# Sums of squares by column groups over strided tokens, turned to token partitions by VectorE's 32x32 transposes

### What does this kernel compute?

```python
def rms_norm(x, g):
    y = xf * lax.rsqrt(jnp.mean(xf * xf, axis=-1, keepdims=True) + EPS)
    return (y * g.astype(jnp.float32)).astype(x.dtype)
...
cq = rms_norm(h @ w_dq, q_norm)
q = rms_norm((cq @ w_uq).reshape(B, T, N_HEADS, QK_DIM), q_hn)
ckv = rms_norm(kv[..., :KV_LORA], kv_norm)
k = rms_norm(jnp.concatenate([k_nope, k_pe], axis=-1), k_hn)
s = jnp.einsum('bqhd,bkhd->bhqk', qblk, k).astype(jnp.float32) * scale
```

### What was edited?

The head sums are taken by four column groups, where group g has the 32 tokens 32g to 32g+31 of each tile of 128, read with a stride, for queries and keys side by side in one PSUM tile (160 + 192 columns). ScalarE's copy `HROW` and TensorE's three transposes (`hst`, with its PSUM tile) go; VectorE transposes the PSUM tile in blocks of 32x32 into SBUF at the start of `head_norm`, and that read releases the tile. `stat` and `kpstat` take their sums in the same form, and the norms have the same transpose on VectorE and one more dependent instruction.

```diff
-    o += [("hsum", 0), ("hst", 0), ("s", 0, 0), ("rk", 0), ("s", 0, 1)]
+    o += [("hsum", 0), ("s", 0, 0), ("rk", 0), ("s", 0, 1)]
...
         o += [("pt", h, t) for t in range(3, QT)] + [("ma", h, 0)] * rows
-        if more:
-            o += [("hst", h + 1)]
         o += [("o", h, 0)]
...
+            def quarters(rows, g):
+                return rows.rearrange("p (t g c) -> p t g c", g=GROUPS, c=COLG)[:, :, g, :]
             def stat(n, before=0, after=0):
...
-                for t in range(QT):
-                    ins = mm(ps[:, 0, t:t + 1], SUM[:, t * P:(t + 1) * P], ONES[:, 0:1], start=True, stop=True)
+                for g in range(GROUPS):
+                    ins = mm(ps[COLG * g:COLG * (g + 1), 0, 0:QT * COLG], ONES[:, 0:COLG], quarters(SUM[:], g), start=True, stop=True)
...
-                for t in range(NKT):
-                    ins = mm(ps[:, 0, t:t + 1], KPSQ[0:ROPE, t * P:(t + 1) * P], ONES[0:ROPE, 0:1], start=True, stop=True)
+                for g in range(GROUPS):
+                    ins = mm(ps[COLG * g:COLG * (g + 1), 0, 0:NKT * COLG], ONES[0:ROPE, 0:COLG], quarters(KPSQ[0:ROPE, :], g),
+                             start=True, stop=True)
...
-                out = [ps[COLG * g:COLG * (g + 1), 0, 0:3 * P] for g in range(GROUPS)]
-                q = (slice(0, 3 * P), slice(2 * P, TOK))
-                for g in range(2):
-                    mm(out[g], ONES[:, 0:COLG], QSQ[:, q[g]], start=True, stop=False)
-                for g in range(2):
-                    mm(out[2 + g], ONES[:, 0:COLG], KSQ[:, 3 * P * g:3 * P * (g + 1)], start=True, stop=True)
-                for g in range(2):
-                    ins = mm(out[g], ONES[lo:hi, 0:COLG], PESQ[lo:hi, q[g]], start=False, stop=True)
-                ins.then_inc(mm_done, 1)
-
-            def head_stat(h):
-
-                ps = begin(("hst", h))
-                was_read(pe, ("hsum", h))
-                for i in range(3):
-                    ins = tr(ps[:, 0, i * P:(i + 1) * P], HROW[:, i * P:(i + 1) * P], EYE[:])
+                rows = [ps[COLG * g:COLG * (g + 1), 0, :] for g in range(GROUPS)]
+                nq, nk = QT * COLG, NKT * COLG
+                for g in range(GROUPS):
+                    mm(rows[g][:, 0:nq], ONES[:, 0:COLG], quarters(QSQ[:], g), start=True, stop=False)
+                for g in range(GROUPS):
+                    mm(rows[g][:, 0:nq], ONES[lo:hi, 0:COLG], quarters(PESQ[lo:hi, :], g), start=False, stop=True)
+                for g in range(GROUPS):
+                    ins = mm(rows[g][:, nq:nq + nk], ONES[:, 0:COLG], quarters(KSQ[:], g), start=True, stop=True)
                 ins.then_inc(mm_done, 1)
...
-            def sum_rows(h):
-                n = ("hsum", h)
-                filled(act, n)
-                A(HROW[:], tile2(n)[:, 0, 0:3 * P], ACT.Copy).then_inc(free_of(n), 1)
...
+            def turned(n, tiles):
+                V.transpose(STURN[:, 0:tiles, :].rearrange("p t c -> p (t c)"), tile2(n)[:, 0, 0:tiles * COLG]).then_inc(free_of(n), 1)
+                was_read(dve, n)
             def norm(n, dim):
                 filled(dve, ("stat", n))
                 s = ("stat", n)
-                V.tensor_scalar(RS[:, 0, 0:QT], tile2(s)[:, 0, 0:QT], 1.0 / dim, EPS, ALU.mult, ALU.add).then_inc(free_of(s), 1)
-                was_read(dve, s)
+                turned(s, QT)
+                link(V.tensor_scalar(RS[:, 0, 0:QT], STURN[:, 0:QT, 0], 1.0 / dim, EPS, ALU.mult, ALU.add))
...
-                n = ("hst", h)
+                n = ("hsum", h)
                 filled(dve, n)
-                V.tensor_tensor(by_group(HST[:]), sums, by_group(KPSS[:]), ALU.add).then_inc(free_of(n), 1)
+                V.transpose(HTURN[:].rearrange("p t c -> p (t c)"), tile2(n)[:, 0, 0:(QT + NKT) * COLG]).then_inc(free_of(n), 1)
                 was_read(dve, n)
-                link(V.scalar_tensor_tensor(out=RS[:, 0, :], in0=HST[:], scalar=1.0 / QK, in1=EPSV, op0=ALU.mult, op1=ALU.add))
-                rsqrt(12)
+                both = slice(0, QT + NKT)
+                link(V.tensor_tensor(HST[:, both], HTURN[:, :, 0], KPSS[:, both], ALU.add))
+                link(V.scalar_tensor_tensor(out=RS[:, 0, both], in0=HST[:, both], scalar=1.0 / QK, in1=EPSV[:, both], op0=ALU.mult, op1=ALU.add))
+                rsqrt(QT + NKT)
```

More of the change, by code:

```diff
@@ L297, in program @@
         KSQ = sb("KSQ", [P, KEYS], R_T[0])
-        HROW = sb("HROW", [P, 3 * P], R_T[0])
+        HTURN = sb("HTURN", [P, QT + NKT, COLG], R_T[0])
         VT = sb("VT", [P, KEYS], R_T[6])
@@ L321, in program @@
         DIAGN = sb("DIAGN", [P, QT, P], R_T[4])
+        STURN = sb("STURN", [P, NKT, COLG], R_T[4])
         DIAGK = [sb(f"DIAGK{t}", [P, P], (R_RAW + UNIT * 4 + 1536 * 4, R_T[0] + KEYS * 4)[t // 4] + t % 4 * P * 4) for t in range(NKT)]
@@ L1243, in _ @@
             head_sums(0)
-            head_stat(0)
             for h in range(HEADS):
@@ L1272, in _ @@
                     modulate(h, 0)
-                if more:
-                    head_stat(h + 1)
                 was_read(pe, ("v", h))
@@ L1706, in _ @@
             values(0)
-            sum_rows(0)
             spread_copy(("rk", 0), RK, NKT)
@@ L1712, in _ @@
                     act.wait_ge(sem("nb_ready"), QT * h + t + 1)
-                    A(p, p, ACT.Exp, bias=NB8[:, t:t + 1], scale=RQ[h % 2][:, t + t // 3:t + t // 3 + 1],
+                    A(p, p, ACT.Exp, bias=NB8[:, t:t + 1], scale=RQ[h % 2][:, t:t + 1],
                       accum_out=SUM8[:, t:t + 1]).then_inc(sem("exp_done"), 1)
@@ L1730, in _ @@
                         round_output(0)
-                    if t == 2 and h + 1 < HEADS:
-                        sum_rows(h + 1)
                     if t == 3 and h + 1 == HEADS:
@@ L2512, in _ @@
             filled(dve, "kpstat")
-            V.tensor_copy(KPSS[:, 6:12], tile2("kpstat")[:, 0, 0:NKT]).then_inc(free_of("kpstat"), 1)
-            was_read(dve, "kpstat")
+            turned("kpstat", NKT)
+            link(V.tensor_copy(KPSS[:, QT:QT + NKT], STURN[:, :, 0]))
             V.tensor_scalar(KPSQ[:], KPRAW[:], VT2[:, V2["gk_pe"]:V2["gk_pe"] + 1], None, ALU.mult).then_inc(sem("kpg_ready"), 1)
@@ L2535, in query_eps @@
                 filled(dve, n)
-                V.tensor_scalar(EPSV[:, 0:3], tile2(n)[:, 0, 0:3], EPS / QL, EPS * EPS, ALU.mult, ALU.add)
-                V.tensor_scalar(EPSV[:, 3:6], tile2(n)[:, 0, 2:QT], EPS / QL, EPS * EPS, ALU.mult, ALU.add).then_inc(free_of(n), 1)
+                turned(n, QT)
+                link(V.tensor_scalar(EPSV[:, 0:QT], STURN[:, 0:QT, 0], EPS / QL, EPS * EPS, ALU.mult, ALU.add))
             def queries(h):
@@ L2582, in head_norm @@
             def head_norm(h):
-                n = ("hst", h)
+                n = ("hsum", h)
                 filled(dve, n)
-                sums = tile2(n)[:, 0, 0:3 * P].rearrange("p (i g c) -> p g i c", i=3, g=GROUPS)[:, :, :, 0]
-                by_group = lambda r: r.rearrange("p (g i) -> p g i", g=GROUPS)
-                V.tensor_tensor(by_group(HST[:]), sums, by_group(KPSS[:]), ALU.add).then_inc(free_of(n), 1)
+                V.transpose(HTURN[:].rearrange("p t c -> p (t c)"), tile2(n)[:, 0, 0:(QT + NKT) * COLG]).then_inc(free_of(n), 1)
                 was_read(dve, n)
-                link(V.scalar_tensor_tensor(out=RS[:, 0, :], in0=HST[:], scalar=1.0 / QK, in1=EPSV, op0=ALU.mult, op1=ALU.add))
-                rsqrt(12)
+                both = slice(0, QT + NKT)
+                link(V.tensor_tensor(HST[:, both], HTURN[:, :, 0], KPSS[:, both], ALU.add))
+                link(V.scalar_tensor_tensor(out=RS[:, 0, both], in0=HST[:, both], scalar=1.0 / QK, in1=EPSV[:, both], op0=ALU.mult, op1=ALU.add))
+                rsqrt(QT + NKT)
                 for t in range(NKT):
-                    V.tensor_scalar(DIAGK[t][:], EYE[:], RS[:, 1, 6 + t:7 + t], None, ALU.mult).then_inc(sem("diag_ready"), 1)
-                link(V.tensor_scalar(RQ[h % 2][:], RS[:, 1, 0:6], QK ** -0.5, None, ALU.mult))
+                    V.tensor_scalar(DIAGK[t][:], EYE[:], RS[:, 1, QT + t:QT + t + 1], None, ALU.mult).then_inc(sem("diag_ready"), 1)
+                link(V.tensor_scalar(RQ[h % 2][:, 0:QT], RS[:, 1, 0:QT], QK ** -0.5, None, ALU.mult))
             def query_root(h, t):
-                c = t if t < 3 else t + 1
-                return RQ[h % 2][:, c:c + 1]
+                return RQ[h % 2][:, t:t + 1]
             def values(h):
```

### What did one profiled run look like?

How to read it: one execution, slowest core, us unless ns; L and a number is a source line. 1 busy time by engine, 2 the same in 40 slices (tenths; PEclk the granted TensorE clock), 3 DMA queues, 4 the chain that set the end, 5 groups by cost and what they waited for, 6 DMA issues and landing times.

```text
span 1573.2 us, 26565 instructions
## 1 busy us (share of the span) xinstructions
PE 1545.1 (98%) x10799; PEld 1495.2 (95%) x10799; DVE 1100.0 (70%) x1888; ACT 747.7 (48%) x1244; POOL 287.9 (18%) x344
## 2 busy tenths in 40 slices
PE   8999999999999999999999999999999999999998
PEld 6988888899999999999999999989999999999998
DVE  5556777766877845666468989997688468568553
ACT  4445555653544423442345766676365335335332
POOL 0011111000056534453253122221000000000000
PEclk9999999999999999999999999999999999999999
DMA  9322332132254534443433288875203222222222
GB/s 331 106 82 88 107 97 89 36 121 81 82 166 150 167 102 134 154 155 111 133 119 101 71 171 176 184 153 131 81 28 94 94 76 79 87 81 75 89 67 80
DMA packets 142465, 178.14 MB, mean 113 GB/s; under 512 B 13025, under 2 KB 121257, under 8 KB 141320
## 3 DMA queue, kind: packets, MB, share of 16 engines
q1 hardware_dynamic: 120128, 109.68, 22.0%
q0 software_dynamic: 21888, 66.66, 17.0%
q10 hardware_dynamic: 328, 0.10, 0.0%
HBM read 148.93 MB, written 2.79 MB: 96 GB/s over the span
## 4 chain that ended last, share of the span: by engine, by line
PE 80%; DVE 12%; ACT 3%; DMA 2%; issue 2%; POOL 0%; DVEq 0%; ACTq 0%; POOLq 0%
PE PS L773 20%; PE PS L775 19%; PE PS L778 19%; PE PS L854 5%; PE PS L856 5%; PE PS L855 5%; DVE YACC L2853 5%; DMA ZACC<-ZTAP 2%; PE PS L1174 1%; PE PS L927 1%; PE PS L1185 1%; DVE PTL L2674 1%; DVE TMP L2268 1%; DVE GP L2817 1%; PE PS L1137 0%
## 5 line engine op out<-in xcount | busy, mean ns | idle before, releaser
L773 PE MATMUL PS<-HH,WH 128*128 128x320 f32 (+1 forms) x1168 | 269.5, 312 | 2.8 <-DVE HL L2279 2.0
L775 PE MATMUL PS<-HL,WH 128*128 128x320 f32 (+1 forms) x1168 | 266.1, 309 | 0.0
L778 PE MATMUL PS<-HH,WL 128*128 128x320 f32 (+1 forms) x1168 | 265.3, 308 | 0.0
L2405 DVE SCALAR_TENSOR_TENSOR X<-PS,MODV,X 128x128 f32<-128x128 f32 (+2 forms) x216 | 81.6, 434 | 183.7 <-PE PS L778 183.7
L773 PEld LDWEIGHTS PS<-HH,WH 128*128 128x128 f32 x1168 | 194.6, 188 | 5.9 <-issue 2.1
L775 PEld LDWEIGHTS PS<-HL,WH 128*128 128x128 f32 x1168 | 196.0, 188 | 0.0
L778 PEld LDWEIGHTS PS<-HH,WL 128*128 128x128 f32 x1168 | 195.8, 188 | 0.0
L2088 DVE TENSOR_TENSOR WL<-RAW,WH 128x2048 fp32r<-128x2048 f32 (+2 forms) x56 | 127.7, 2280 | 64.0 <-ACT WH L1492 63.8
L773 PE MATMUL PS<-HIDH,WH 128*128 128x320 f32 x704 | 162.4, 311 | 0.9 <-DVE HIDL L2337 0.9
L1856 ACT ACTIVATE BGW<-BGW,SC 128x512 f32<-128x512 f32 x112 | 80.8, 723 | 172.0 <-DVE BGACC L2227 120.7
L695 POOL TENSOR_TENSOR BGACC<-BGACC,BGW 128x512 f32<-128x512 f32 x97 | 132.7, 1369 | 158.4 <-ACT BGW L1856 157.3
(11 more groups left out here) (406 smaller groups left out, 3221.3 us busy)
## 6 DMA issues: line engine op xcount, KB each, us to landing
BGW<-in_w_mod POOLq DMA_DIRECT2D x112, 256.0 KB, 3.0
RAW<-in_ffn_w_gate SPq DMA_DIRECT2D x22, 1024.0 KB, 5.4
RAW<-in_ffn_w_up SPq DMA_DIRECT2D x22, 1024.0 KB, 5.4
MODA<-in_w_mod POOLq DMA_DIRECT2D x48, 256.0 KB, 4.1
RAW<-in_ffn_w_down SPq DMA_DIRECT2D x16, 768.0 KB, 4.6
RAW<-in_ffn_w_down SPq DMA_DIRECT2D x8, 1024.0 KB, 5.1
RAW<-in_conv_w_pw SPq DMA_DIRECT2D x16, 512.0 KB, 5.3
WL<-RAW POOLq DMA_DIRECT2D x8, 1024.0 KB, 9.8
```

What stands on the lines that cost most here:

```text
L773: mm(o, wh, xh, start=first, stop=False)
L775: mm(o, wh, xl, start=False, stop=False)
L778: ins = mm(o, wl, xh, start=False, stop=last)
L2405: ins = V.scalar_tensor_tensor(out=X[:, m, t:t + b - a], in0=tile2(n)[:, bank, a:b], scalar=g, in1=X[:, m, t:t + b - a], op0=ALU.mult, op1 ...
```

### How fast was the old version?

| what | value |
|---|---|
| time, median of 3 runs | 1576.32 us (1574.65 to 1578.91) |
| the profiled execution: its own time / span | 1575.14 us / 1573.2 us |
| PE busy | 1545.1 us (98% of the span) |
| PEld busy | 1495.2 us (95%) |
| DVE busy | 1100.0 us (70%) |
| ACT busy | 747.7 us (48%) |
| chain that ended last | PE 80%, DVE 12%, ACT 3%, DMA 2%, issue 2% |
| mean granted TensorE clock | 0.997 |

### What was predicted before the run?

TensorE, busy 98% of the span, was taken to bound the kernel where the change acts. The terms 3 x (3.1 + 1.7) + 1 - 5 gave about +10 us, so 1586 us, range 1577 to 1593.

### Faster or slower?

New time over old: 1.0118, so slower.

| | before | with the change |
|---|---|---|
| time, median (range), 4 runs each | 1576.59 us (1574.65 to 1578.91) | 1595.12 us (1594.34 to 1596.32) |
| ratio, 95% interval | | 1.0118 (1.01 to 1.0135) |
| span of the profiled execution | 1573.2 us | 1594.5 us |
| PE busy | 1545.1 us | 1545.3 us |
| DVE busy / ACT busy | 1100.0 / 747.7 us | 1105.3 / 744.2 us |

What follows compares the result with a forecast made beforehand.

Steps and rivals of the forecast that it cites:

- Its direction: Whole kernel: slower at a chance of 0.74, within 0.3% 0.14, faster by over 0.3% 0.12.
- a wait for the sums' tile: Even heads 2, 4, 6: modulation product waits until VectorE frees the tile near 167.1; values end 3.1 us later.
- the saving of 5 us outside the head loop: Five norms and rotary key sums, as four concurrent short matmuls: about 0.8 us saved per norm, 1 us for the keys.
- the price of the even heads: Heads 2, 4 and 6: 3.1 us of later work plus 1.7 us of lower clock each, 3 x (3.1 + 1.7).
- the fallen clock: After TensorE idles about 5 us in an even head, granted clock falls as to 0.50 before, costing an estimated 1.7 us.
- head 7: Last odd head: no term of its own; odd heads were given a wait of about 0.3 us at the first weighted product.
- the wait in odd heads: First weighted product of odd heads: a similar wait for the tile of about 0.3 us; the sum has + 1.
- the other side: Head loop: VectorE's norm comes early enough, the wait vanishes, all 11 us stay, 1565.5 us; faster by over 0.3% 0.12.
- the norms: Outside the head loop: sums of five norms and rotary keys get shorter on TensorE, 5 us saved.
- the head sums: In the head loop: 512 columns instead of 768 save 0.5 us a head, three dropped transposes 0.3 us; 6 us.

### Why was the prediction wrong, and where it was right?

The main cause of the slowdown of 18.5 us is that the head sums' PSUM tile is released late. Before, ScalarE copied the sums out of PSUM at once; with the change, VectorE releases the tile with its transpose, at the start of the head norm, behind the rotation and the low parts of the probabilities and rotary queries. TensorE's fixed order of four tiles comes round to that tile earlier. TensorE waits 5.0 us for it in heads 2, 4 and 6 and 2.0 us in head 7, and the granted clock falls to 0.50 in or right after each of these waits. With VectorE's transpose moved ahead of the rotation, and all else of the change kept, the kernel took 1570.8 us. With the kernel before changed in nothing but that VectorE releases the tile at the head norm, it took 1597.5 us.

The prediction said 1586 us, 1577 to 1593, and the measured 1595.1 us lie beyond. Its direction held, and so did its main mechanism, a wait for the sums' tile ahead of the modulation product with a fallen clock behind it. Three steps failed: the saving of 5 us outside the head loop (1.1 us measured, alone in the kernel before), the price of the even heads (14.4 us, measured 18.3, with the fallen clock as the larger half of the excess), and head 7, which was not in the sum (2.4 us). Point by point:

- **The wait was foreseen almost to the tenth.** The prediction found from the tile order that the modulation product of every even head meets the sums' tile again, and read from VectorE's timeline when the tile would be free: 167.1 us, and the product started at 167.39. It said 5.0 us from the product to the values (0.9 and 4.1); in the changed kernel with 19 filler matmuls put into each wait of the even heads (1590.1 us), which held the clock up, it was 5.00 in all three. With the clock held the values came 3.5 us later than before in the head, where it had 3.1.
- **The fallen clock was sized too small.** It was priced at 1.7 us a head, by the one such stretch that the old trace had, at the start of the attention. That stretch lasted 3.4 us (110.9 to 114.3), and what stood before it was no single wait: TensorE waited 0.94 us until 108.17 and 0.84 us until 109.75, and was busy from then on, where the prediction had it idle to 111. Behind the waits of 5.0 us the work done at 0.50 took 4.5, 6.4 and 4.5 us. With filler matmuls in the wait the three heads took 7.1 us less from the product to the values (2.04, 2.97 and 2.05) instead of 5.1. All three even heads together came out 18.3 us longer (5.75, 6.38 and 6.14), where the prediction had 14.4: 2.0 us of the difference are the clock, 1.1 the later values, and 0.9 came after the values.
- **Head 7 was missing from the sum.** The prediction took the wait in odd heads as 0.3 us at the first weighted product, 1 us in all, and heads 1, 3 and 5 did lose 1.1 us together. But head 7 (307.07 to 324.61 us before) has no modulation product, so the sums' tile comes round one place later, at the second weighted product, and VectorE has the split of an earlier head's output to do ahead of its norm. The wait there was 2.01 us (0.49 before), the clock fell to 0.50 as well, and the stretch took 19.97 us against 17.54: 2.4 us.
- **The saving outside the head loop failed as a step.** The prediction had 0.8 us for each of five norms and 1 us for the rotary keys, 5 us in all. On TensorE a norm's sums did go from 1.2 us to 0.5, but with this part alone in the kernel before, the time fell by 1.1 us, from 1576.1 to 1574.9 (ratio 0.9989, interval 0.9979 to 0.9999). Ahead of the attention 2.0 us were kept. Of the three norms between the later stages, one saved nothing, because TensorE then waited 0.48 us for VectorE's diagonals, and the convolution stage took about 2 us back; that its taps waited 1.1 us longer for DMA sums accounts for a part of this, and the remainder is not traced. The step took a saving on the busiest engine as one of the kernel, without asking which chain bounds each stage. In the trace of the change as made the first head started only 0.5 us earlier. The kernel with filler matmuls has the same code up to there, and in its trace the first head started 1.65 us earlier than before: the mean granted clock from 103 to 127 us was 0.93 in it, as in the kernel before, and 0.86 in the trace of the change. So 1.1 us of this belong to the single execution, and single traces settle the start to about 1 us only. In both TensorE waited 2.4 us there for the rotary queries' DMA (0.9 before).
- **The rest adds up.** Over the profiled spans: 18.3 us (even heads), 1.1 (heads 1, 3, 5) and 2.4 (head 7), less the 0.5 us of the start, are 21.3 us, which is the difference of the spans; behind the attention nothing was won or lost. By the medians it is 18.5 us; which of the terms are smaller in the median execution, the single traces don't show. The sum of the prediction was 14.4 + 1 - 5 = 10.
- **The way to the other side was real.** The prediction named it: if VectorE's norm came early enough, the wait would vanish. With the transpose moved ahead it did, and the kernel took 5 us less than before, not the 11 us that the prediction had put there. The terms that were too large are the norms (5 us, measured 1.1) and the head sums (6 us, measured about 4, the difference of 1574.9 and 1570.8). Of the head sums' part the three even heads kept only 0.3 us each, as TensorE then waited 0.5 us for VectorE's diagonals of the keys.

On the clock, the Trainium skill ("TensorE: Matmul & The Clock Gate", section "Why this matters for your kernels") says that an idle gap between bursts of matmuls can put TensorE back to its lower clock. The trace agrees, with 0.50 granted for about 4.5 us of work after a wait of 5.0 us, and here also after one of 2.0 us. On the layout, the Trainium skill ("VectorE: DVE Perf Modes", section "The three transpose paths") says that VectorE's transpose works in separate blocks of 32x32 only. The sums are laid out in four column groups to fit it. No run here tries a larger block; the transpose of 352 columns out of PSUM took 0.54 to 0.55 us.

### What carries over to other kernels?

When a buffer is handed round in a fixed order, the price of a change is not only how long its reader works but where the release stands in the reader's own order. Before giving a release from an engine that is idle to one that is busy, write down who takes the same buffer next and what the new owner still has to do before it. If the new reader is right for the work, move the read ahead to the point where the data is ready and leave the arithmetic on it where it was; here that turned a loss of 18.5 us into a gain of 5. Add to every new idle stretch of TensorE what the clock costs behind it, and count a saving on the busiest engine only for stages in which no other chain is close behind.

### What did the runs show of the hardware?

- A wait of 2.0 us was followed by a granted clock of 0.50 (332.3 to 334.0 us). In the stretch of 2.3 us that held it, TensorE was busy 0.29 us. In heads 1, 3 and 5 waits of 1.34 us were followed by a clock of 1.00.
- The fallen clock cost 2.0 to 3.0 us per event after waits of the same 5.0 us (7.04, 7.97 and 7.05 us for work that takes 5.00 at the full clock), with 4.5, 6.4 and 4.5 us of the work at 0.50.
- Up to the first head, two kernels of the same code there (the change as made, and the one with filler matmuls) started that head at 125.80 and 124.67 us, with a mean granted clock of 0.86 and 0.93 from 103 to 127 us. A difference of 1 us there between two single traces need not come from a change.
- Filler matmuls in the wait (4.29 us of 128x128 ones) kept the clock at 1.00 even though 0.76 us of idle time remained, and they took nothing from the engines at work beside them: the transpose that ends the wait started 9.19 us after the head's first transposed block, against 9.18 without them.
- Twelve column-group matmuls over strided tokens (sums and rotation start at 158.90 and 160.18 us) took 1.28 us, against 1.54 us (158.83 to 160.37) for six of 384 contiguous columns: a saving of 0.26 us a head where the column counts, 512 against 768, had promised 0.5.
